# Expert down-projection weights fetched as plain 128-row tiles instead of four consecutive rows per partition

**Trace summary.** How to read it: one execution, slowest core, us unless ns; L and a number is a source line. 1 busy time by engine, 2 the same in 40 slices (tenths; PEclk the granted TensorE clock), 3 DMA queues, 4 the chain that set the end, 5 groups by cost and what they waited for, 6 DMA issues and landing times.

```text
span 1265.7 us, 17988 instructions
## 1 busy us (share of the span) xinstructions
PE 1176.6 (93%) x6940; PEld 490.6 (39%) x6940; DVE 429.3 (34%) x824; ACT 126.8 (10%) x254; POOL 93.7 (7%) x116
## 2 busy tenths in 40 slices
PE   5999898995999999999999999999999999999996
PEld 1765676853333333333333333333333333333332
DVE  3685884125222223322222222222332222222224
ACT  3101112213100000000000000000000000000001
POOL 1503653002000000000000000000000000000000
PEclk9999899996999999999999999999999999999999
DMA  9999313447489999999999999999999999999995
GB/s 357 363 412 387 117 67 133 144 143 280 167 345 422 422 422 421 422 422 422 422 422 423 422 422 422 423 422 422 422 423 422 422 422 423 422 422 422 423 422 227
DMA packets 79343, 459.90 MB, mean 363 GB/s; under 512 B 13580, under 2 KB 13816, under 8 KB 27224
## 3 DMA queue, kind: packets, MB, share of 16 engines
q1 hardware_dynamic: 77752, 458.50, 88.8%
q10 hardware_dynamic: 1568, 1.08, 0.3%
HBM read 458.51 MB, written 1.05 MB: 363 GB/s over the span
## 4 chain that ended last, share of the span: by engine, by line
PE 50%; DMA 24%; SPq 11%; DVE 2%; ACT 1%; issue 1%; DVEq 0%
DMA ring<-in_w_gu 24%; PE ps L767 16%; PE ps L807 12%; SPq L342 11%; PE ps L458 4%; PE ps L739 3%; PE ps L681 3%; PE ps L613 2%; PE ps L651 2%; PE ps L760 2%; PE ps L789 2%; PE ps L585 1%; PE ps L796 1%; ACT zone L938 1%; PE ps L488 1%
## 5 line engine op out<-in xcount | busy, mean ns | idle before, releaser
L767 PE MATMUL ps<-ring,zone 128*64 128x512 f32 x2016 | 468.0, 602 | 28.1 <-DMA ring<-in_w_gu 24.1
L767 PEld LDWEIGHTS ps<-ring,zone 128*64 128x64 f32 x2016 | 131.5, 137 | 357.7 <-issue 227.0
L807 PE MATMUL ps<-ring,zone 128*64 128x512 f32 x1000 | 221.6, 595 | 7.1 <-ACT zone L938 7.1
L1340 DVE TENSOR_TENSOR x_tok<-x_tok,ps 128x512 f32<-128x512 f32 x128 | 82.0, 682 | 267.9 <-PE ps L739 267.9
L807 PEld LDWEIGHTS ps<-ring,zone 128*64 128x64 f32 x1000 | 69.0, 137 | 137.7 <-issue 124.5
L458 PE MATMUL ps<-hT,ring 128*128 128x256 f32 x448 | 102.8, 389 | 2.7 <-ACT hT L857 2.7
L1353 DVE TENSOR_SCALAR zone<-ps 128x512 f32<-128x512 f32 x32 | 22.1, 692 | 226.2 <-PE ps L767 226.2
L935 ACT ACTIVATE zone<-zone 128x512 f32<-128x512 f32 x32 | 20.2, 630 | 779.1 <-DVE zone L1353 779.1
L458 PEld LDWEIGHTS ps<-hT,ring 128*128 128x128 f32 x448 | 86.1, 195 | 20.0 <-issue 8.4
L1334 DVE TENSOR_TENSOR zone<-ps,zone 128x512 f32<-128x512 f32 x32 | 22.1, 692 | 173.6 <-PE ps L807 173.6
L739 PE MATMUL ps<-zone 64*128 64x512 f32 x256 | 72.8, 641 | 1.6 <-DVE zone L1334 0.9
(11 more groups left out here) (278 smaller groups left out, 769.9 us busy)
## 6 DMA issues: line engine op xcount, KB each, us to landing
ring<-in_w_gu SPq DMA_DIRECT2D x252, 1024.0 KB, 26.2
ring<-in_w_down SPq DMA_DIRECT2D x125, 1024.0 KB, 24.5
ring<-in_w_ada SPq DMA_DIRECT2D x24, 1024.0 KB, 17.0
ring<-in_w_in SPq DMA_DIRECT2D x16, 1024.0 KB, 15.4
ring<-in_w_glu SPq DMA_DIRECT2D x4, 1024.0 KB, 12.0
ring<-in_w_out SPq DMA_DIRECT2D x4, 1024.0 KB, 4.9
zone<-in_w_gu SPq DMA_DIRECT2D x3, 1024.0 KB, 6.9
ring<-in_w_attn_o SPq DMA_DIRECT2D x2, 1024.0 KB, 14.2
```

The lines of the kernel that those rows point to most:

```text
L767: last = mm(ps[CAP * h:CAP * h + CAP, b, :], hg[:, j, :], w[:, 0, D * b + 512 * h:D * b + 512 * h + 512], start=False, stop=(j == GU_PIECE ...
L807: last = mm(ps[CAP * h:CAP * h + CAP, 3, :], actT[:, k % 4, k // 4, :], wk[:, 512 * h:512 * h + 512], start=False, stop=(j == DN_PIECES - ...
L1340: V.tensor_tensor(x_tok[:, t, 512 * h:512 * h + 512], x_tok[:, t, 512 * h:512 * h + 512], ps[:, 6 + h, :], ALU.add).then_inc(S["comb_add"], 1)
```

**Timings so far.**

- median of 3 runs: 1268.92 us (1267.51 to 1269.03)
- profiled execution: 1267.51 us, span 1265.7 us, granted TensorE clock 0.985
- TensorE matmul busy: 1176.6 us, 93%
- VectorE busy: 429.3 us, 34%
- ScalarE busy: 126.8 us, 10%
- SyncE's load queue: 77752 packets, 458.50 MB, 88.8% of 16 engines' span
- chain that ended last: PE 50%, DMA 24%, SPq 11%

**Task.**

```python
def expert_block(args):
    e, tok, wt = args
    xb = h_pad[tok]
    gu = xb @ w_gu[e] + b_gu[e]              # w_gu[e]: 1024 x 2048
    gate = jnp.minimum(gu[:, :D_FF], SWIGLU_LIMIT)
    up = jnp.clip(gu[:, D_FF:], -SWIGLU_LIMIT, SWIGLU_LIMIT)
    act = (up + 1.0) * gate * jax.nn.sigmoid(SWIGLU_ALPHA * gate)
    y = act @ w_down[e] + b_down[e]          # w_down[e]: 1024 x 1024
    return y * wt[:, None].astype(y.dtype)
```

**Patch.** Two expressions change. The source of a w_down piece is addressed as tiles of 128 consecutive rows: partition p gets the rows 128 k + p and 128 (k + 1) + p, two runs of 1024 floats that lie 512 KB apart, where before it got two consecutive rows, one run of 2048 floats. To match, transpose j reads 128 consecutive columns of `act_`, where before it read every fourth column, beginning at j. The number of loads, the bytes of each, the slots, the order of the pieces and all waits stay as they are.

```diff
@@ expert_piece (SyncE)
                 if j < GU_PIECES:
                     return w_gu[0, bass.ds(e, 1)].rearrange("e (k p) n -> p (e k) n", p=P)[:, j:j + 1, :]
                 k = DN_ROWS[j - GU_PIECES]
-                return w_down[0, bass.ds(e, 1)].rearrange("e (h p q) n -> p (e h) q n", h=2, p=P)[:, k // 4, k % 4:k % 4 + 2, :]
+                return w_down[0, bass.ds(e, 1)].rearrange("e (k p) n -> p (e k) n", p=P)[:, k:k + 2, :]
@@ item (TensorE)
                 for j in range(4):
-                    last = nc.tensor.transpose(ps[:, j // 2, P * (j % 2):P * (j % 2) + P], act_[:, :].rearrange("p (n q) -> p q n", q=4)[:, j, :], ident)
+                    last = nc.tensor.transpose(ps[:, j // 2, P * (j % 2):P * (j % 2) + P], act_[:, P * j:P * j + P], ident)
                     if j % 2 == 1:
                         last.then_inc(S["actT_up"], 1)
```

**Forecast.** The prediction took the expert stage's load stream as the limit. It summed 1268.9 + 8.9 (w_down packets) - 0.1 (transposes) = 1277.7 us, lowered to 1277.0 us, range 1268.8 to 1280.0.

**After the run.** New time over old: 1.0072, so slower.

The changed kernel takes 1277.21 us (median of 6 runs, 1275.25 to 1277.77); the kernel before, run beside it, takes 1267.36 us (median of 6, 1266.60 to 1269.03). The ratio is 1.0072, with a 95% interval of 1.0059 to 1.0083: slower by 0.72%, or 9.85 us. The profiled execution took 1277.72 us with a span of 1275.9 us.

The account below looks back on a forecast made before the run.

Parts of the forecast that it names:

- the load stream as the limit: Expert stage: 16 DMA engines busy throughout 400 to 1200 us at 422 GB/s; 29.81 us for an expert of 12.58 MB.
- 9.4 ns per packet: DMA engines: price per packet beside 0.0368 ns per byte, from 310.6 ns for 8192 B and 84.7 ns for 2048 B.
- a rate of 409.7 GB/s: Load stream: a 4 KB packet takes 160 ns, so a w_down piece takes 2.56 instead of 2.48 us, 0.075 us more.
- 8.9 us: Expert stage, 360 to 1245 us: 119 w_down pieces at 0.075 us more each, all on the path.
- its start of 1268.9 us: Whole kernel: the time before the change, to which the forecast added 8.9 us and from which it took 0.1 us.
- Its step down from 1277.7 to 1277.0 us: Final sum: lowered because the 2 KB stretch may owe some of its loss to something other than packet size.
- a gain of about 0.1 us per expert: Four transposes reading act_ without a stride: perhaps 0.1 us per expert, hidden by loads in all but the last experts.
- The strongest way to no loss: Load stream: 4 KB packets run as fast as 8 KB ones, time stays at 1268.8 us; chance within 0.2% was 0.24.

**Why the prediction was right.**

**What bounds the stage.** The prediction took the load stream as the limit of the expert stage, from rows in which the 16 DMA engines are busy throughout at 422 GB/s. The changed kernel shows the same engines full from 400 to 1200 us at 418 GB/s, and TensorE's wait for w_gu pieces grew from 24.1 to 35.7 us, while TensorE's own matmul time fell by 2.1 us. That is a stage whose end the loads set. It begins with a lead of the loads: up to 600 us the kernel before never waits for a w_gu piece, the changed one for 2.1 us. What the stream loses while the lead lasts shows up later, as waits: from 600 to 1200 us these were 21.9 us before and 30.6 us after.

**The main cause.** The change keeps bytes, order and waits, and cuts each 8 KB run of w_down into two of 4 KB, which adds 512 packets per expert. A packet costs a DMA engine about 10 ns beside its bytes. An expert took 30.14 us in place of 29.81, and 0.325 us x 16 engines / 512 packets = 10.2 ns. That it is the count of packets, which with the bytes fixed is the same as their size, and neither the place of the reads in HBM nor the transposes, is shown by four kernels, all against 1267.93 us. With 4 KB runs that are neither 512 KB apart nor part of a closed block the time was 1278.15 us. With the closed block but 8 KB runs it was 1268.00 us. With the transposes changed alone it was 1267.56 us. With w_gu cut into 4 KB runs instead of w_down, 1024 more packets per expert, it was 1287.39 us: 19.5 us more for twice the packets, beside 9.85 us for the change itself. What a DMA engine does in the 10 ns is not shown.

**The size of it.** The prediction took 9.4 ns per packet from two full stretches of the kernel before, 422 GB/s with 8 KB packets and 387 GB/s with 2 KB packets, and from it a rate of 409.7 GB/s for 4 KB packets alone. A stream with one third of such pieces then gives about 418 GB/s, which is what the changed kernel moved. The pace of two experts in the middle of the stage gives 10.2 ns for the change, 9.5 ns for the 4 KB runs 8 KB apart, and 9.3 ns for w_gu in 4 KB runs. So the loss at 2 KB was a fair measure for 4 KB, and the step from it by a fixed price per packet held.

**The sum.** The prediction had 8.9 us, for the packets of 119 w_down pieces between 360 and 1245 us. From the first expert's transposes to the last's the stage grew by 9.3 us, the medians by 9.85 us (ratio 1.0072, interval 1.0059 to 1.0083, which is 7.5 to 10.5 us). One part of the loss wasn't in the sum: between 360 and 400 us the changed stream dipped to 246 GB/s and fell behind by 1.5 us of loads, of which packets at the later rate account for 0.4 us, so about 1 us (an estimate) has a cause that was not tried. That the forecast of 1277.0 us lies 0.2 us from the measured 1277.21 us is luck: its start of 1268.9 us was 1.5 us above the 1267.36 us that the kernel before took beside the changed one, and its step of 8.1 us was 1.75 us short of the 9.85 us, and the two misses cancel. Its step down from 1277.7 to 1277.0 us, made in case the 2 KB stretch lost time for some other reason, wasn't called for: the loss came out above 8.9 us.

**The transposes.** Forecast was a gain of about 0.1 us per expert, hidden by the loads. The prediction compared the strided weight load, 209 ns, with 190 ns of another unstrided one; without the stride it took 140 ns, so this reading was too cautious. The matmuls fell only from 283 to 273 ns. The four matmuls of an expert went from 0.75 to 0.66 us on the timeline, and alone, without the new loads, they moved the time by a ratio of 0.9993 (0.9984 to 1.0003), which is not to be told from none. Part of their gain turned into longer waits, for w_gu from 24.1 to 25.0 us and for ScalarE from 7.1 to 7.8 us.

**The other side.** The strongest way to no loss was that 4 KB packets run as fast as 8 KB ones. They don't: 418 GB/s against 422 GB/s with a third of the bytes in them, 414 GB/s with two thirds.

The Trainium skill's page "DMA: Bandwidth & Descriptors", section "Why small descriptors are slow (HBM only)", states a fixed overhead of about 3 cycles per packet, and 32 bytes of descriptor metadata for each DMA operation beside it. By the 850 MHz of its section "Where 436 GB/s comes from" the first is, as an estimate, 3.5 ns; the second, at the 0.037 ns per byte that the two stretches of the kernel before give, about 1.2 ns. The runs agree with an overhead that is fixed per packet, but they show 9.3 to 10.2 ns, and the measurement decides.

**What to carry to other kernels.**

Where the DMA engines are full, count packets as well as bytes: 128 more packets for a piece of 1 MB cost 0.08 us here, and a layout that gives each partition one run of 8 KB in HBM in place of two of 4 KB was worth a strided read in a transpose that the loads hide. Two full stretches of one trace with different packet sizes give the price of a packet, and with it a change of layout can be sized before it is built. Which rows a partition gets was free here as long as its run stayed whole and the other operand followed the same order: 1268.00 us with pieces out of a closed 1 MB block, 1267.93 us without. A forecast that lands close can still be two misses that cancel, so compare the step with the measured step, and not only the times.

**What the runs showed of the hardware.**

How long SyncE's issue instructions take changed with the packets in the stream. These are its loads of the two tensors, ns min/median/max, in the kernel before and then in the changed one:

```profile
L342 SPq DMA_DIRECT2D ring<-in_w_gu x252: 328/1921/3402, 203.6 to 1213.0; - x126
L342 SPq DMA_DIRECT2D ring<-in_w_down x125: 327/333/1772, 243.9 to 1224.4; - x125
```

```profile
L342 SPq DMA_DIRECT2D ring<-in_w_gu x252: 327/912/4128, 206.3 to 1225.0; - x126
L342 SPq DMA_DIRECT2D ring<-in_w_down x125: 367/1997/6007, 246.5 to 1238.5; - x125
```

The median for w_down rose from 333 to 1997 ns, while that for w_gu, whose loads are untouched, fell from 1921 to 912 ns; the shortest for w_down, 327 and 367 ns, hardly differ. The time from issue to landing of a w_gu piece fell from 26.2 to 20.4 us, so loads entered the queue later, and the issuing queue's share of the chain that ended last rose from 11% to 21%. This looks like a new bottleneck, and the rows speak against it. From 400 to 1200 us the DMA engines stayed full. A piece takes 2.5 us of the stream and 20 us from issue to landing, so some eight were under way at a time. SyncE still waited 145.7 us of these 800 us for a free slot (280.0 us before). With w_gu in 4 KB runs instead that wait was down to 38.5 us, and the price per packet, 9.3 ns, was no higher. No run changed the issue alone, and what fills up and holds it was not tried.

A weight load of a 128x128 float32 tile for the transposes took 209 ns with a stride of four floats, also 209 ns with a stride of two, and 140 ns without a stride. The Trainium skill's page "SBUF — State Buffer", section "Door 1: The DMA port swizzle", speaks of 16-byte lines of SBUF, with full rate where at least two accesses fall into a line and a penalty for each access that crosses to a new one. The 140 ns against 209 ns agree with that for stride four. With stride two, where two reads fall into each line, the runs do not agree: 209 ns again, and the measurement decides.
